# An expert gather of 8 KB rows made into two gathers of 4 KB rows

### What does this kernel compute?

```python
def expert_block(args):
    xb, ib, wb = args
    ug = jnp.take(u_exp, ib, axis=0)
    vg = jnp.take(v_exp, ib, axis=0)
    hid = jnp.einsum("td,thkd->thk", xb, ug).astype(jnp.float32)
    act = jax.nn.gelu(hid) * wb
    return jnp.einsum("thk,thkd->td", act, vg.astype(jnp.float32))
```

### Which lines change?

The table `experts` (16384 rows of 8 KB) becomes two tables, `expert_u` and `expert_v` (16384 rows of 4 KB each). Each gather becomes two with the same indices, u first, into the two halves of the same buffer. Each has a semaphore of its own; VectorE waits for u alone, TensorE for v alone.

```diff
--- before.py
+++ after.py
@@ -390,7 +390,8 @@
     xf_in = [sem(f"xf_in{i}") for i in range(2)]
     xn_in = [sem(f"xn_in{i}") for i in range(2)]
     staged = [sem(f"staged{i}") for i in range(STAGE + 2 * MORE_STAGE)]
-    got = [sem(f"rows_in{i}") for i in range(NBUF)]
+    got_u = [sem(f"u_rows_in{i}") for i in range(NBUF)]
+    got_v = [sem(f"v_rows_in{i}") for i in range(NBUF)]
     stored = sem("y_stored")
 
     split_hi, lo_dve, lo_pool = sem("split_hi"), sem("split_lo_dve"), sem("split_lo_pool")
@@ -629,8 +630,10 @@
                         pool.wait_ge(added, n - NBUF + 1)
                     else:
                         by_pe(pool, BUF_AFTER[n // 2])
-                    pool.indirect_dma_start(buf[n % NBUF][:, :], None, ins["experts"],
-                                            bass.IndirectOffsetOnAxis(idx[:, n:n + 1], 0)).then_inc(got[n % NBUF], 16)
+                    pool.indirect_dma_start(buf[n % NBUF][:, 0:D], None, ins["expert_u"],
+                                            bass.IndirectOffsetOnAxis(idx[:, n:n + 1], 0)).then_inc(got_u[n % NBUF], 16)
+                    pool.indirect_dma_start(buf[n % NBUF][:, D:], None, ins["expert_v"],
+                                            bass.IndirectOffsetOnAxis(idx[:, n:n + 1], 0)).then_inc(got_v[n % NBUF], 16)
             elif k == "final":
                 pool.wait_ge(ysq_done, 2)
                 link(pool.tensor_tensor(one(Y_SS), one(Y_SS), one(Y_SS1), ALU.add))
@@ -873,7 +876,7 @@
 
             for n in range(GROUPS[group][0], sum(GROUPS[group])):
                 pe.wait_ge(diag_ready, n + 1)
-                pe.wait_ge(got[n % NBUF], 16 * (n // NBUF + 1))
+                pe.wait_ge(got_v[n % NBUF], 16 * (n // NBUF + 1))
                 if n == 0:
                     for j in (2, 3):
                         read_out(pe, LAST_IN_BANK[j])
@@ -1514,7 +1517,7 @@
                 link(ts(wt[:, part], wt[:, part], sel1[:, hd, 2:3], None, ALU.mult))
             elif k == "dots":
                 for n in range(GROUPS[s[1]][0], sum(GROUPS[s[1]])):
-                    dve.wait_ge(got[n % NBUF], 16 * (n // NBUF + 1))
+                    dve.wait_ge(got_u[n % NBUF], 16 * (n // NBUF + 1))
                     if n >= 2:
                         dve.wait_ge(dotted, n - 1)
                     dve.tensor_tensor_reduce(junk[:, n % 2, :], buf[n % NBUF][:, 0:D], xe[:, :], 1.0, 0.0, ALU.mult, ALU.add,
@@ -1591,7 +1594,7 @@
             "keys": a["peer_keys"][0].reshape(HC, NK, P).transpose(2, 0, 1),
             "g_ffn": a["norm_ffn"][0], "g_fin": a["norm_final"], "d": a["s5_d"][0],
             "w_glu": a["s5_w_glu"][0].reshape(2, P, HALF).transpose(1, 0, 2),
-            "experts": np.concatenate([a["peer_u"][0], a["peer_v"][0]], 1)}
+            "expert_u": a["peer_u"][0], "expert_v": a["peer_v"][0]}
 
 
 def core_layout(a, core):
```

### What does the profiler show before the change?

One profiled execution on the slowest core, in us unless ns is written; L12 is line 12 of the kernel. 1 busy time (PEld: TensorE's weight loads), 2 busy tenths in 40 slices (PEclk: granted clock), 3 DMA queues, 4 the chain that ended last, 5 costly groups with the idle time before them and its releaser, 6 DMA issues.

```text
span 707.4 us, 6697 instructions; the slowest of 8 cores (701.9 to 707.4 us)
## 1 busy us (share of the span) xinstructions
PE 542.9 (77%) x2029; PEld 283.8 (40%) x2050; DVE 475.7 (67%) x1157; ACT 215.9 (31%) x449; POOL 305.3 (43%) x268
## 2 busy tenths in 40 slices
PE   2987979999949988987784955876875775767764
PEld 1445547655526544883232322332332332323321
DVE  5956798888997766636849549459368467386444
ACT  5744317445618353123202112121111112021112
POOL 2871846766755952333362422422432432433300
PEclk9997989999969899998897886876888987898999
DMA  8980600845584599999999999999999999999992
GB/s 251 320 269 22 215 24 15 266 118 165 162 235 120 142 318 304 293 338 341 339 340 341 331 332 343 343 339 341 324 340 345 337 340 326 342 343 340 345 326 88
DMA packets 44946, 190.33 MB, mean 269 GB/s; under 512 B 4720, under 2 KB 4976, under 8 KB 28272
## 3 DMA queue, kind: packets, MB, share of 16 engines
q0 software_dynamic: 18432, 134.23, 55.8%
q1 hardware_dynamic: 25904, 54.95, 25.5%
q10 hardware_dynamic: 576, 0.74, 0.5%
HBM read 189.38 MB, written 0.52 MB: 268 GB/s over the span
## 4 chain that ended last, share of the span: by engine, by line
PE 29%; DMA 27%; DVE 23%; issue 9%; POOL 7%; ACT 4%; POOLq 0%; SPq 0%; DVEq 0%; ACTq 0%
DMA rows<-in_experts,idx 24%; PE main L881 10%; PE main L1065 4%; PE main L850 4%; PE main L849 4%; PE main L848 4%; DVE w L1152 3%; DVE junk L1520 3%; ACT w L702 1%; POOL w L567 1%; DMA stage<-in_weights 1%; DVE match L1506 1%; DVE match L1507 1%; DMA con<-in_con 1%; DVE chosen L1508 1%
## 5 line engine op out<-in xcount | busy, mean ns | idle before, releaser
L881 PE MATMUL main<-rows,diag 128*128 128x512 f32 x512 | 270.6, 692 | 108.8 <-ACT diag L660 108.8
L632 POOL DMA_INDIRECT rows<-in_experts,idx x128 | 137.3, 1073 | 250.3 <-PE main L881 210.1
L1520 DVE CUSTOM_DVE_ANT_0 junk<-rows,x_expert 128x1024 f32<-128x1024 f32 x128 | 153.9, 1224 | 126.8 <-DMA rows<-in_experts,idx 126.5
L881 PEld LDWEIGHTS main<-rows,diag 128*128 128x128 f32 x512 | 111.6, 223 | 267.1 <-issue 134.6
L848 PE MATMUL main<-w,x_split 128*128 128x512 bf16 (+1 forms) x246 | 90.1, 366 | 16.8 <-DVE w L1152 13.3
L850 PE MATMUL main<-w,x_split 128*128 128x512 bf16 (+1 forms) x254 | 93.1, 367 | 0.4
L849 PE MATMUL main<-w,x_split 128*128 128x512 bf16 (+1 forms) x249 | 91.7, 368 | 0.9 <-issue 0.5
L822 ACT ACTIVATE gel<-hid 128x4 f32<-128x4 f32 (+2 forms) x37 | 7.6, 205 | 248.5 <-DVE hid L1520 248.5
L1152 DVE TENSOR_TENSOR w<-stage,w 128x512 bf16<-128x512 f32 x36 | 38.5, 1091 | 14.7 <-ACT w L702 14.0
L567 POOL TENSOR_TENSOR w<-stage,w 128x512 bf16<-128x512 f32 x26 | 36.5, 1417 | 27.3 <-ACT w L702 27.2
L660 ACT ACTIVATE diag<-con,fac 128x128 f32<-128x128 f32 x128 | 41.4, 391 | 8.5 <-DVE fac L1117 8.1
(11 more groups left out here) (330 smaller groups left out, 677.7 us busy)
## 6 DMA issues: line engine op xcount, KB each, us to landing
stage<-in_weights SPq DMA_DIRECT2D x62, 256.0 KB, 5.4
late_stage<-in_weights SPq DMA_DIRECT2D x54, 256.0 KB, 4.4
wq<-in_weights SPq DMA_DIRECT2D x4, 2048.0 KB, 20.7
x_turned<-in_x_turned SPq DMA_DIRECT2D x8, 512.0 KB, 6.5
x_rows<-in_x_rows SPq DMA_DIRECT2D x8, 512.0 KB, 8.1
more_stage<-in_weights SPq DMA_DIRECT2D x12, 256.0 KB, 9.2
rows<-in_experts,idx POOLq DMA_INDIRECT x128, 21.9
mem_t<-in_mem_turned SPq DMA_DIRECT2D x1, 1024.0 KB, 16.6
```

The costliest lines, as they stand in the source:

```text
L632: pool.indirect_dma_start(buf[n % NBUF][:, :], None, ins["experts"], bass.IndirectOffsetOnAxis(idx[:, n:n + 1], 0)).then_inc(got[n % NBUF] ...
L881: mm = pe.matmul(sum_ps[j][:, :], diag[:, n % 8, :], buf[n % NBUF][:, D + j * HALF:D + (j + 1) * HALF], start=n == 0, stop=n == SLOTS - 1)
L1520: dve.tensor_tensor_reduce(junk[:, n % 2, :], buf[n % NBUF][:, 0:D], xe[:, :], 1.0, 0.0, ALU.mult, ALU.add, hid[:, n:n + 1]).then_inc(dott ...
```

### How fast was the old version?

| | before |
|---|---|
| time, median of 3 runs | 718.07 us (717.43 to 730.27) |
| span of the profiled execution, slowest core | 707.4 us |
| spans of the other cores | 701.9 to 707.2 us |
| TensorE busy | 542.9 us (77%) |
| VectorE busy | 475.7 us (67%) |
| GpSimd busy | 305.3 us (43%) |
| ScalarE busy | 215.9 us (31%) |
| HBM read | 189.38 MB |
| chain that ended last | PE 29%, DMA 27%, DVE 23%, issue 9%, POOL 7%, ACT 4% |

### What was predicted before the run?

The prediction took the kernel to be bound by data movement where the change acts. From 718 us it added 8 for packets and took off 1.5 for the earlier u: about 724 us, with a range of 714 to 746 us.

### What happened to the run time?

Change in run time: +6.4%.

| | before | after |
|---|---|---|
| time, median of 5 runs | 718.07 us (716.93 to 730.27) | 766.55 us (763.98 to 769.99) |
| span of the slowest core, profiled execution | 707.4 us | 762.2 us (its own time: 764.92 us) |
| HBM read | 189.38 MB | 189.38 MB |
| GpSimd busy | 305.3 us (43%) | 433.8 us (57%) |

The changed kernel is slower: the ratio is 1.0638 (95% interval 1.0606 to 1.067).

A forecast was written before the change was run, and what follows sets the result against it.

The forecast's parts named there:

- the one on GpSimd: GpSimd's 128 more gathers: a pair of issues takes 2.75 us of the megabyte's 3.1 us, so the queue should stay full.
- the stage is bound by data movement: From about 330 us to the last row, the sixteen DMA engines are busy 0.99 of the time at 337 GB/s.
- savings don't count: TensorE, VectorE and GpSimd wait for rows or one another inside the transfer time; their savings don't count before the end.
- The packets' term: On the DMA engines, the same bytes in twice as many packets were to cost +8 us.
- The straight line through two mean lengths: Packet cost from 385 ns (8 KB) and 111 ns (2.1 KB): about 15 ns per packet, 45 ns per KB; 16 us.
- halving it: Half of the line's 16 us taken, since the other queue's very small packets make the fixed part look larger.
- The 1.5 us for the earlier u: At the end, u rows land before v rows; the last product can overlap the last v rows, giving back about 1.5 us.
- The forecast of 716 us: Strongest way to the other side: memory alone sets the packets' time, only the earlier u is left; 716 us.

### Why was the prediction wrong?

It forecast 724 us with 746 as the upper bound; the time was 766.55. By main cause: the number of gathers that GpSimd issues was doubled, and that makes the four cores of one of the chip's two dies end late (here the late die; the other is the better die). With nothing changed but a second gather of 16 rows of 64 bytes behind each gather of 8 KB rows, the kernel took 757.7 us against 711.09 on the same chip, 47 us more where the changed kernel took 48 to 50 more. With SyncE instead of GpSimd issuing a small DMA of as many packets and completions, it took 718.6 us against 709.81, and no die fell behind. The loss has two parts. In the changed kernel the better die ended 23 to 32 us later than before, and the late die another 18 to 23 us behind it; with the 16 small rows these were 11 and 26 us. The parts don't simply add, because the late die isn't bound by transfers.

- The step that failed is the one on GpSimd: a pair of issues takes 2.75 us of the 3.1 us that a slot's megabyte takes to move, "so the queue should stay full". The arithmetic was good (1.02 + 1.06 us and two gaps of 0.27 make 2.62), and when GpSimd was made about as busy with a product instead of a second gather, the ratio was 1.0007. But a second gather does what its busy time doesn't show: on one die, waits between VectorE's dependent operations grew from nothing of note to 0.9 to 7.6 us. The block of operations with which VectorE selects the next 16 experts took 11.7 to 11.9 us in the kernel with SyncE's 16 packets, on all cores, and 12.7 to 27.3 us on the slowest core of the changed kernel.
- That the stage is bound by data movement was right for the better die, whose DMA engines stayed busy 0.99 of the time, and it stopped being true for the late one, where the share fell to 0.84 from 330 to 410 us. That the engines' "savings don't count" there was taken to mean that their delays don't count either. While VectorE's block lasts, TensorE gets no factors, so no buffer came free for up to 14 us, and the transfers stopped (a DMA share of 0.14 for 4 us). A block of 13.4 to 15.5 us, as it was on all cores when GpSimd had the extra product, was still bridged.
- The packets' term had the right sign and was too small: +8 us forecast, against 23 us measured on the better die. Two rows of 4 KB took 407 ns of an engine there where one of 8 KB took 385: 22 ns more, not half of 15. The straight line through two mean lengths, one of them from an earlier stage with other traffic, wasn't fit for it, and halving it had no row behind it. The better die's whole delay was 32 us in the first job and 23 in a later one. About 10 us of it came with every added small DMA of 16 packets for a slot, split rows or not (the better die ended at 716.0 us with the gather of 16 small rows, and the kernel took 718.6 with SyncE's 16 packets). With u and v rows side by side in one table the better die ended at 717.0 us, with two tables at 727.9 and 737.1 us, but these are three jobs on at least two chips, so what the two tables cost isn't told apart from what the chip does. The Trainium skill's page "HBM Reference", under "Specifications (TRN2)", gives each core of a pair about 358 GB/s; the 337 GB/s of before lies 6% below it and fits.
- The 1.5 us for the earlier u was a term of the right kind and half the size: the last v rows landed about 0.7 us after the last u rows, and that much overlapped the last product. It could not have mattered beside 48 us.
- The forecast of 716 us, if packet number had no price, falls with the rest.

How the doubled gathers delay the semaphore waits of another engine, and why on one die only, isn't shown: the trace has no releaser for most of these waits. The late die was cores 0 to 3 in the first job, cores 4 to 7 in the job of the one-table kernel, and cores 0 to 3 in all 18 executions with doubled gathers on the chip of the two jobs after it; so it isn't always the same die, but which one it is may be a property of the chip. It is more than the lag that the kernel before also has at times: in 7 of its 26 executions in these jobs two neighbouring cores ended late and the time was 717 to 728 us, while with doubled gathers of 128 partitions the median core of one die was 16 to 46 us behind that of the other in all 29. Whether the same thing is at work in both isn't known. Nor is it known whether a limit lies in the rate of gathers or in their total. One run speaks for the rate: with each gather made in two of 64 partitions, as many gathers came more slowly (895.7 us for the kernel), and the block stayed at 12.0 to 12.2 us in 51 of 56 cases.

### What carries over to other kernels?

Don't split a large gather on GpSimd only to let one consumer start earlier: each further indirect DMA had a price that neither its bytes nor its busy time showed, here 47 us for 128 small ones on each core, where SyncE's 128 small DMAs cost 9 us. Before trusting that engines off the critical path have slack, ask how long a stretch of theirs the buffers can bridge; here twelve buffers bridged blocks of 12 to 15 us and not one of 23. And when a run gets slower, read the spans of all cores first: both dies lost transfer rate here, one of them lost time to VectorE's waits too, and the slowest core alone would have mixed the two.

### What did the runs show of the hardware that was not expected?

- Doubled gathers from GpSimd made one die 18 to 32 us later than the other in the profiled executions of all five runs that left the row gathers on 128 partitions, with waits of 0.9 to 7.6 us in front of VectorE's short dependent operations.
- The issue of a gather costs GpSimd about the same for few rows: 1053 ns mean for 16 rows of 64 bytes, 1073 ns for 128 rows of 8 KB.
- Two gathers of 64 partitions for one of 128 took 547 ns instead of 385 for each 8 KB row, and the kernel 895.7 us instead of 710.33.
- 128 packets of 64 bytes for each slot, on SyncE's queue beside the gathers, cost 31 us (741.93 against 711.09), though they add only 1 MB and the rows' own packets took no longer; 16 such packets cost 9 us (718.6 against 709.81).
- A product of 128x256 floats on GpSimd behind each gather lengthened VectorE's block of selection from 11.8 us to between 13.4 and 15.5 us on all cores, and the kernel took no longer (710.65 against 710.33 us).
